# A fused two-block transformer kernel: third glu chunk ahead of k1, attention's last eight rounds two units later, its norm in three groups

**Profile.** The page is one execution under the profiler, slowest core; times in us unless marked ns, Lnnn a source line. Parts: engine busy times, 40 slices in busy tenths (PEclk is TensorE's granted clock), DMA queues, the critical chain, the costliest instruction groups (busy, mean ns, idle before and its releaser), DMA issues.

```text
span 761.8 us, 9087 instructions
## 1 busy us (share of the span) xinstructions
PE 736.0 (97%) x3430; PEld 597.5 (78%) x3430; DVE 483.4 (63%) x664; ACT 397.1 (52%) x521; POOL 174.5 (23%) x124
## 2 busy tenths in 40 slices
PE   5979999999999999999999999999999999999998
PEld 4868777777877888888888888877778888888886
DVE  4697785999967656555556354677746655653531
ACT  5544667575487455444445354569845455443330
POOL 1368899897700003000000000150001000000000
PEclk9989999999999999999999999999999999999999
DMA  9865444453536555655664656644334556455530
GB/s 292 227 189 165 154 158 160 150 192 128 186 131 247 194 166 169 197 187 170 199 198 142 218 164 195 208 141 149 111 111 160 171 166 196 167 190 192 195 138 28
DMA packets 81899, 131.44 MB, mean 173 GB/s; under 512 B 3888, under 2 KB 34632, under 8 KB 81856
## 3 DMA queue, kind: packets, MB, share of 16 engines
q1 hardware_dynamic: 81200, 129.25, 51.7%
q0 software_dynamic: 576, 1.35, 0.9%
q10 hardware_dynamic: 80, 0.26, 0.1%
HBM read 129.60 MB, written 1.25 MB: 172 GB/s over the span
## 4 chain that ended last, share of the span: by engine, by line
PE 73%; DVE 11%; ACT 9%; DMA 3%; issue 2%; POOL 1%; SPq 0%; ACTq 0%; DVEq 0%; POOLq 0%
PE acc L1535 22%; PE acc L1537 22%; PE acc L1536 22%; DVE aux L909 5%; PE aux L1216 4%; DMA raw<-w_in_dram 3%; ACT w_hi L556 3%; DVE w_lo L865 2%; PE aux L1259 1%; DVE gates L1046 1%; ACT conv L807 1%; POOL w_lo L541 0%; ACT L702 0%; ACT k_t L610 0%; DVE conv L1124 0%
## 5 line engine op out<-in xcount | busy, mean ns | idle before, releaser
L865 DVE TENSOR_TENSOR w_lo<-raw,w_hi 128x2048 fp32r<-128x2048 f32 x98 | 223.0, 2276 | 130.9 <-ACT w_hi L556 130.9
L556 ACT ACTIVATE w_hi<-raw 128x2048 fp32r<-128x2048 f32 (+1 forms) x119 | 225.7, 1899 | 144.6 <-PE acc L1537 133.4
L1535 PE MATMUL acc<-w_hi,h_hi 128*128 128x512 f32 x640 | 257.7, 403 | 7.7 <-DVE tok L920 4.4
L1537 PE MATMUL acc<-w_hi,h_lo 128*128 128x512 f32 x640 | 251.0, 392 | 0.0
L1536 PE MATMUL acc<-w_lo,h_hi 128*128 128x512 f32 x640 | 250.2, 391 | 0.0
L1535 PEld LDWEIGHTS acc<-w_hi,h_hi 128*128 128x128 f32 x640 | 121.1, 189 | 33.1 <-DVE tok L920 4.9
L1537 PEld LDWEIGHTS acc<-w_hi,h_lo 128*128 128x128 f32 x640 | 120.7, 189 | 26.4
L1536 PEld LDWEIGHTS acc<-w_lo,h_hi 128*128 128x128 f32 x640 | 121.0, 189 | 23.3
L541 POOL TENSOR_TENSOR w_lo<-raw,w_hi 128x2048 fp32r<-128x2048 f32 x21 | 96.7, 4604 | 4.7 <-ACT w_hi L556 4.7
L909 DVE SCALAR_TENSOR_TENSOR aux<-glu_t,vec_t,aux 128x256 f32<-128x256 f32 x232 | 94.3, 484 | 0.0
L446 POOL TENSOR_TENSOR rstd<-ms,nhalf 128x2 f32<-128x2 f32 x4 | 8.7, 2183 | 351.3 <-DVE ms L892 351.3
(11 more groups left out here) (218 smaller groups left out, 643.8 us busy)
## 6 DMA issues: line engine op xcount, KB each, us to landing
raw<-w_in_dram SPq DMA_DIRECT2D x30, 1024.0 KB, 5.2
raw<-w_down_dram SPq DMA_DIRECT2D x26, 1024.0 KB, 5.0
raw<-w_gate_up_dram SPq DMA_DIRECT2D x44, 512.0 KB, 4.7
raw<-w_up_dram SPq DMA_DIRECT2D x16, 1024.0 KB, 5.4
raw<-w_in_dram SPq DMA_DIRECT2D x16, 512.0 KB, 6.2
raw<-w_out_dram SPq DMA_DIRECT2D x8, 1024.0 KB, 5.1
raw<-w_proj_attn_dram SPq DMA_DIRECT2D x4, 1024.0 KB, 5.1
raw<-w_proj_conv_dram SPq DMA_DIRECT2D x4, 1024.0 KB, 5.1
```

The source lines that it names most:

```text
L556: nc.scalar.activation(w_hi[:, u % SPLIT, 0:nk, :], raw[:, u % RAW, 0:nk, :], ACT.Copy)\
L865: nc.vector.tensor_tensor(w_lo[:, u % SPLIT, 0:nk, :], raw[:, u % RAW, 0:nk, :], f(w_hi[:, u % SPLIT, 0:nk, :]), ALU.subtract).then_inc(w_ ...
L1535: nc.tensor.matmul(o, x_h, w_hi[:, slot, j, :], start=begin_, stop=False)
L1537: mm = nc.tensor.matmul(o, x_l, w_hi[:, slot, j, :], start=False, stop=end_)
```

**Starting point.**

| | before |
|---|---|
| median of three runs | 762.36 us (761.44 to 762.84) |
| profiled execution, its own time | 763.56 us |
| its span | 761.8 us |
| TensorE busy | 736.0 us (97%) |
| VectorE busy | 483.4 us (63%) |
| ScalarE busy | 397.1 us (52%) |
| GpSimd busy | 174.5 us (23%) |
| DMA | 131.44 MB, mean 173 GB/s |

**Task.**

```python
def first_block(x, ...):
    h = rms_norm(x, attn_norm_w[l])
    proj = h @ w_in[l]                                    # 1024 -> 7168 columns
    q, k, v, u, g = jnp.split(proj, splits, axis=-1)
    q = rms_norm(q.reshape(B, S, N_HEADS, 2, HEAD_DIM), q_norm_w[l])
    k = rms_norm(k.reshape(B, S, N_HEADS, 2, HEAD_DIM), k_norm_w[l])
    ...
    a = diff_attention(q[0], q[1], k[0], k[1], v, lam, rel_bias)  # softmax(q1 k1) - lam * softmax(q2 k2), then @ v
    a = rms_norm(a, subln_w[l]) * (1.0 - lam_init)        # per head, over 128 columns
    y_a = a.reshape(B, S, ATTN_WIDTH) @ w_proj_attn[l]
    u_a, u_b = jnp.split(u, 2, axis=-1)
    c = causal_depthwise_conv(u_a * jax.nn.sigmoid(u_b), conv_w[l], conv_b[l])   # 31 taps, 1024 channels
    c = jax.nn.silu(layer_norm(c, conv_ln_w[l], conv_ln_b[l]))
    y_b = c @ w_proj_conv[l]
    g_a, g_b = jnp.split(jax.nn.sigmoid(g + gate_b[l]), 2, axis=-1)
    x = x + (g_a * y_a + g_b * y_b) @ w_out[l]
    ...
```

**Change tried.** The third glu chunk `u(2)` takes the place of `k(1)` in the order of the weights, and `k(1)` the next one. The last eight attention rounds begin at units 18 to 25 instead of 16 to 23. The convolution's quotas become 11, 10 and 12 operations a unit for three ranges of units instead of 11, 8 and 13. The attention norm on GpSimd is done in three groups of rounds (8, 4, 4; at units 19, 26, 28) instead of two of 8 (19 and 26). The pairs of heads are turned at units 26 (two), 27 and 29 instead of 24, 25 and 28 (two), and the high and low parts of the last pair are made inside unit 29's channel norm, the low part between the two halves of the scaling. By the program's rules this gives: convolution operations done by the end of unit 16, 144 instead of 124; the last one in unit 26 and the channel norm at unit 27 as before.

```diff
--- before.py
+++ after.py
@@ -64,7 +64,7 @@
     k = lambda g: ("k", g, w["w_in"], D + CW * g, None, half, KT)
     v = lambda g: ("v", g, w["w_in"], 2 * D + CW * g, None, half, KT)
     u = lambda i: ("u", i, w["w_in"], 3 * D + 256 * i, D, half, KT)
-    out = [u(0), q(0), k(0), u(1), v(0), q(1), k(1), u(2), v(1), u(3)]
+    out = [u(0), q(0), k(0), u(1), v(0), q(1), u(2), k(1), v(1), u(3)]
     out += [("g", i, w["w_in"], 5 * D + CW * i, None, half, KT) for i in range(4)]
     out += [("pa", i, w["w_proj_attn"], CW * i, None, half, KT) for i in range(2)]
     out += [("pc", i, w["w_proj_conv"], CW * i, None, half, KT) for i in range(2)]
@@ -122,7 +122,7 @@
         low_no.append(counts[on_pool(u)])
 
 
-    ATT = [*range(8, 24)]
+    ATT = [*range(8, 16), *range(18, 26)]
     NA = 2 * H
 
 
@@ -133,7 +133,7 @@
     for i in range(4):
         avail[i] = end["u", i] + 1
     for s in range(NU + 1):
-        n = 11 if s < 9 else 8 if s < 17 else 13
+        n = 11 if s < 15 else 10 if s < 21 else 12
         pairs = sum(1 for i in range(4) if avail[i] <= s)
         quota[s] = max(0, min(n, 2 * TAPS * pairs - done_ops))
         done_ops += quota[s]
@@ -338,7 +338,7 @@
             return aux[:, 0:3:2, 0:k]
 
         SCORE_BANK, CONV_BANK = [0, 2], 1
-        A_BANK = [2, 2, 0, 3]
+        A_BANK = [2, 0, 0, 3]
 
         def conv_acc(ct):
             return aux[:, CONV_BANK, S * (ct % 2):S * (ct % 2 + 1)]
@@ -360,7 +360,8 @@
                 2 * (order + 1) + (4 if kind == "pc" else 0)
 
         QK = [(ch[0], ch[1]) for ch in chunks if ch[0] in ("q", "k")]
-        a_steps = {24: (0,), 25: (1,), 28: (2, 3)}
+        a_steps = {26: (0, 1), 27: (2,), 29: (3,)}
+        A_GROUPS = [(19, 0, 8), (26, 8, 12), (28, 12, 16)]
 
         def qk_bank(i, t):
 
@@ -484,19 +485,19 @@
                         power(rstd[:, st, :], ms[:, st, :], mean_sq, st + 1, rstd_ready)
                         if st == 2:
                             qk_epsilon(2)
-                for g in range(2):
-                    if s == ATT[8 * g + 7] + 4 - g:
-                        heads = slice(8 * g, 8 * g + 8)
-                        pool.wait_ge(a_squared, 8 * g + 8)
-                        pool.wait_ge(a_eps, g + 1)
+                for j, (at_, n0, n1) in enumerate(A_GROUPS):
+                    if s == at_:
+                        heads = slice(n0, n1)
+                        pool.wait_ge(a_squared, n1)
+                        pool.wait_ge(a_eps, j + 1)
                         nc.gpsimd.tensor_tensor(a_ms[:, heads], a_ss[:, heads], a_e[:, heads], ALU.add).then_inc(a_mean, 1)
-                        power(a_r[:, heads], a_ms[:, heads], a_mean, g + 1, a_pow)
-                        pool.wait_ge(a_kept, 8 * g + 8)
-                        pool.wait_ge(a_pow, g + 1)
+                        power(a_r[:, heads], a_ms[:, heads], a_mean, j + 1, a_pow)
+                        pool.wait_ge(a_kept, n1)
+                        pool.wait_ge(a_pow, j + 1)
                         for qb in range(2):
-                            at_ = a_tok[:, qb, CW * g:CW * (g + 1)].rearrange("p (a b) -> p a b", b=P)
+                            cols = a_tok[:, qb, P * n0 // 2:P * n1 // 2].rearrange("p (a b) -> p a b", b=P)
                             rr = a_r[:, heads].rearrange("p (a b) -> p b a", b=2)[:, qb, :]
-                            nc.gpsimd.tensor_tensor(at_, at_, spread(rr, P), ALU.mult).then_inc(a_scaled, 1)
+                            nc.gpsimd.tensor_tensor(cols, cols, spread(rr, P), ALU.mult).then_inc(a_scaled, 1)
                 for pair in range(3):
                     if s == ADDED[pair]:
                         pool.wait_ge(conv_done, 2 * TAPS * (pair + 1))
@@ -658,7 +659,7 @@
                         for j in range(2):
                             pair_high(m_hi, 2 * i + j, j, up_turned, 2 * i + j + 1, up_hi)
                 for at_, pairs in a_steps.items():
-                    if s == at_ + 1:
+                    if s == at_ + 1 and at_ != LN + 2:
                         for g in pairs:
                             if g == 0:
                                 act.wait_ge(gains_ready, 1)
@@ -768,10 +769,11 @@
                                              accum_out=a_ss[:, n:n + 1]).then_inc(a_squared, 1)
                         nc.scalar.activation(a_tok[:, qb, P * hd:P * (hd + 1)], aux[:, 3, 0:P], ACT.Copy)\
                             .then_inc(a_kept, 1)
-                        if n % 8 == 7:
-                            act.wait_ge(exped, 2 * n + 2)
-                            nc.scalar.activation(a_e[:, n - 7:n + 1], st_sum[:, n - 7:n + 1, 0], ACT.Square,
-                                                 scale=EPS ** 0.5).then_inc(a_eps, 1)
+                        for _, n0, n1 in A_GROUPS:
+                            if n == n1 - 1:
+                                act.wait_ge(exped, 2 * n + 2)
+                                nc.scalar.activation(a_e[:, n0:n1], st_sum[:, n0:n1, 0], ACT.Square,
+                                                     scale=EPS ** 0.5).then_inc(a_eps, 1)
                 if s == end["pc", 1]:
                     for g in (2, 3):
                         pair_high(y_hi, g, STAGE[g], mix_turned, g + 1, mix_hi)
@@ -799,6 +801,7 @@
                 if s == LN + 2:
                     act.wait_ge(ln_var, 1)
                     nc.scalar.activation(ln_r[:, :], ln_r[:, :], ACT.Sqrt).then_inc(ln_sd, 1)
+                    pair_high(y_hi, 3, A_BANK[3], a_turned, 4, a_hi, gains[:, 0:1])
                     for hf in range(2):
                         if hf:
                             split_high(s + 1 + LEAD)
@@ -944,6 +947,13 @@
                 nc.vector.tensor_tensor(y_lo[:, n, :], aux[:, n, 0:S], f(y_hi[:, n, :]), ALU.subtract)\
                     .then_inc(o2_lo, 1)
 
+            def a_low(g):
+                dve.wait_ge(a_hi, g + 1)
+                nc.vector.scalar_tensor_tensor(
+                    out=y_lo[:, 2 * g:2 * g + 2, :], in0=aux[:, A_BANK[g], :].rearrange("p (a b) -> p a b", a=2),
+                    scalar=gains[:, 0:1], in1=f(y_hi[:, 2 * g:2 * g + 2, :]), op0=ALU.mult,
+                    op1=ALU.subtract).then_inc(a_lo, 1)
+
             dve.wait_ge(vec_ready, 1)
             for kt in range(UK):
                 if kt % 2 == 0:
@@ -972,13 +982,9 @@
                         for j in range(2):
                             pair_low(m_hi, m_lo, 2 * i + j, j, up_hi, 2 * i + j + 1, up_lo)
                 for at_, pairs in a_steps.items():
-                    if s == at_ + 1:
+                    if s == at_ + 1 and at_ != LN + 2:
                         for g in pairs:
-                            dve.wait_ge(a_hi, g + 1)
-                            nc.vector.scalar_tensor_tensor(
-                                out=y_lo[:, 2 * g:2 * g + 2, :], in0=aux[:, A_BANK[g], :].rearrange("p (a b) -> p a b", a=2),
-                                scalar=gains[:, 0:1], in1=f(y_hi[:, 2 * g:2 * g + 2, :]), op0=ALU.mult,
-                                op1=ALU.subtract).then_inc(a_lo, 1)
+                            a_low(g)
                 if s == end["pc", 0] + 1:
                     for g in range(2):
                         pair_low(y_hi, y_lo, g, STAGE[g], mix_hi, g + 1, mix_lo)
@@ -1135,6 +1141,8 @@
                     for hf in range(2):
                         ch = conv[:, 4 * hf:4 * hf + 4, :]
                         nc.vector.tensor_tensor(ch, ch, again(ln_r[:, :], 4), ALU.mult).then_inc(ln_y, 1)
+                        if hf == 0:
+                            a_low(3)
                     for hf in range(2):
                         if hf:
                             split_low(s + 1 + LEAD)
@@ -1383,7 +1391,7 @@
                     channel_sum(conv, 0)
                 if s in a_steps:
                     for g in a_steps[s]:
-                        pe.wait_ge(a_scaled, 2 * (g // 2) + 2)
+                        pe.wait_ge(a_scaled, max(2, 2 * g))
                         claim([A_BANK[g]], a_lo, g + 1)
                         turn_pair(a_tok, g, A_BANK[g]).then_inc(a_turned, 1)
                 if s == end["pc", 1]:
```

**Estimate beforehand.** TensorE was taken to set the time (736.0 us of work in 761.8), so only idle time could be won: -3 + 0.5 + 0.5 = -2 us on 762.36, predicted 760.2 us, range 757.3 to 763.3.

**After the run.** The edit hardly moved the run time (-0.42%).

The changed kernel takes 758.80 us (median of six, 758.37 to 759.15) against 761.41 us (six, 761.06 to 762.84) for the kernel before. The medians lie 2.6 us apart. The recorded ratio, estimated from the single runs, is 0.9958, with a 95% interval of 0.9946 to 0.9969: 2.4 to 4.1 us, about 0.4%, faster.

A forecast was written before the change was run, and what follows sets the result against it.

The forecast's parts named there:

- fuller units 9 to 13: Units 9 to 13, given more convolution operations by the new quotas: a loss of 0.5 us.
- last head pair: Ahead of unit 30: wait of about 1.5 us for its low part, mostly eating unit 32's 1.16 us wait; costs 0.5 net.
- The main cause: 157 to 205 us: VectorE busy 47.2 of 48.0 us, convolution the load; 80 to 107 us has 6.1 us free.
- How much work moved: By end of unit 16, 144 convolution operations instead of 124: 20 x 0.39 = 7.8 us leaves VectorE's saturated stretch.
- How much of it came back: TensorE lost 2.4 us from 157 to 205 us and 1.5 from 107 to 157; about 3 of these 3.9 return.
- The rival that did not come: VectorE late to the channel norm delays unit 30 and those behind: 764.5 us; no own chance given, slower overall 0.20.

**Why the prediction was right.**

**The size and direction.** 2 us less had been forecast, and a time of 760.2 us, with a range of 757.3 to 763.3; the kernel took 758.80 us against 761.41, 2.6 us less by the medians, 2.83 us less by TensorE's unit starts from unit 8 to unit 32. The direction was right and the measured time lies in the range. The sum had been 3 us won, 0.5 lost to the fuller units 9 to 13, 0.5 lost by the last head pair; the traces give about 3.4, 0.45 and 0.1.

**The main cause.** The gain is VectorE's convolution brought forward by the new quotas, which the earlier third glu chunk makes possible. VectorE was busy 47.2 of 48 us from 157 to 205 us and had 6.1 us free from 80 to 107; TensorE's idle time in the full stretch went from 2.4 us to none. Two kinds of run show it. With nothing moved but VectorE relieved (29 of the 31 taps computed on 64 of 256 columns, which leaves that part of the convolution out, 2.19 instead of 4.40 us for eleven operations), the kernel before took 757.85 us (762.05 us with its taps whole; ratio 0.9952), and its units 8 to 32 169.44 instead of 172.99 us: the same few us, won from VectorE's load alone. With the same taps cut, the changed kernel took 169.76 us for these units, so with VectorE relieved the change has nothing left to win. And with only the old quotas put back into the changed kernel, units 8 to 32 took 173.48 us instead of 170.16, and the kernel 762.12 us, ratio to before 1.0001: the gain gone. About 1.5 us of that last difference is not VectorE's: with the old quotas GpSimd's sum of a finished pair of tiles (1.56 us) falls into unit 17 ahead of probabilities that TensorE waits for, and unit 17 takes 7.92 instead of 6.45 us. So VectorE's share in this comparison is 1.8 us, and that the earlier convolution is the gain rests more on the two runs with the taps cut. With neither the new quotas nor the new order, attention's shift is worth nothing (units 8 to 32 take 173.44 us against 172.99 before).

**How much work moved.** The prediction let 20 operations of 0.39 us, 7.8 us, leave the full stretch. By the program's list 144 instead of 124 operations are due by the end of unit 16. By TensorE's units VectorE lost 4.6 us of work in units 17 to 26 (65.5 to 60.9 us) and took on as much in units 9 to 13 (23.7 to 28.3 us): it began 74 instead of 60 operations in units 9 to 16, 14 more and not 20. The mechanism was right and this step too large.

**How much of it came back.** The prediction counted 3.9 us of TensorE's idle time between 107 and 205 us, expected 3 us back, and took off 0.5 us for the fuller units 9 to 13. TensorE's unit starts say 3.36 us from unit 8 to 28, all in one. Of that, 0.44 us is the turning of the last pair, four matmuls that moved from unit 28 to unit 29 and so won nothing; 2.92 us is idle time, 0.4 us more than the 2.5 forecast. This term was undersized by that much. The idle time in the profile is a floor, since the ends of matmuls are modelled at 0.39 us while they follow each other every 0.227 us, so a gap under about 0.16 us does not show. In units 25 to 28 the run with the taps cut took 1.6 us off TensorE's time in the kernel before, where the profile had listed 1.4 us of waits (0.5 and 0.9), of which 0.3 stayed.

**The fuller units 9 to 13.** 0.5 us had been set for them. Units 8 to 13 cost nothing (39.94 us in both), though VectorE's idle time in units 9 to 13 fell from 9.4 to 4.8 us. The price came in unit 14, a wait of 1.28 us for VectorE:

```profile
108.67 1.07 PE L1224 MATMUL aux<-ident,tok 128*128 128x128 f32 x8 [1.28 <-DVE probs L1022]
```

But most of it is not VectorE's. With four taps moved from unit 13 to unit 14 this wait went, and one of 1.2 us for ScalarE stood behind it, with 0.4 us gained. That one belongs to the third glu chunk, wherever it stands: its sigmoid among the exponentials of attention makes ScalarE load two tables, 1.28 us each. It stood in unit 16 before the change. So the step was right in size (0.4 to 0.45 us for 0.5, the larger figure from the old quotas put back) and had not seen that the other engine follows directly.

**The last head pair.** The forecast was a wait of about 1.5 us ahead of unit 30 which mostly eats the 1.16 us wait for the gates ahead of unit 32, net 0.5 us. Its own numbers give less: the low part at 224.2 less 1.1, TensorE there at 221.9, so a wait of 1.2 us, and next to nothing net. VectorE and TensorE of the changed kernel:

```profile
213.50 0.42 DVE L1137 TENSOR_SCALAR ln_r<-aux 128x256 f32<-128x256 f32 x1
214.40 1.75 DVE L1139 RECIPROCAL ln_r<-ln_r 128x256 f32<-128x256 f32 x1 [0.49 <-ACT ln_r L803]
216.19 1.22 DVE L1143 TENSOR_TENSOR conv<-conv,ln_r 128x1024 f32<-128x1024 f32 x1
217.33 0.74 DVE L952 SCALAR_TENSOR_TENSOR y_lo<-aux,gains,y_hi 128x512 fp32r<-128x512 f32 x1
217.99 1.21 DVE L1143 TENSOR_TENSOR conv<-conv,ln_r 128x1024 f32<-128x1024 f32 x1
...
226.66 1.28 DVE L1062 TENSOR_TENSOR gates<-acc,gates 128x512 f32<-128x512 f32 x2
```

```profile
218.13 0.50 PE L1543 MATMUL acc<-w_hi,y_hi 128*128 128x512 f32 x1 [1.22 <-DVE y_lo L952]
```

The low part ends at 218.07 and unit 30 starts at 218.13, after a wait of 1.22 us. The gates end at 227.94, and TensorE takes unit 32 at 229.16, with no wait. So a wait of 1.22 us came and the one of 1.16 us went. Units 29 to 32 took 23.97 us instead of 23.44, 0.53 us more, but 0.44 of these are the turning of the pair on TensorE, moved there out of unit 28. The pair's net cost is about 0.1 us. That the 0.53 matches the forecast 0.5 is chance: the step was oversized. The same pair without the new quotas added 0.40 us to these units, which is the turning and no more. The part placed ahead of both halves of the scaling instead gave back 0.34 us and no more, because the wait for the gates returned with 0.47 us: two chains, one to unit 30 and one to unit 32, lie within about 1 us of each other here.

**The rival that did not come.** VectorE late for the channel norm, 764.5 us, had been named as the strongest other way. In the changed kernel TensorE's wait for that norm's squares is 0.8 us, as before (0.9). Units 25 to 27, where attention now still runs, did grow by 1.3 us, to 21.5 us, and with the old quotas put back to 23.3, with waits of 0.6 us for ScalarE's a_tok and 1.1 us for VectorE's probs. So the new quotas hold this back; whether by the operations done before unit 17 or by 12 instead of 13 a unit at the end, no run tells apart.

**What to carry to other kernels.**

Where an engine off the critical path is full in one stretch and has room in the one before, moving its own work forward can be worth more than moving what waits for it: here 4.6 us of VectorE's work left the full stretch and the kernel won 2.8 us, while moving the waiting work alone gave nothing. Check such a reading by making the full engine's work cheap in the kernel before: that run gave 3.5 us here, a good guess at what relief can win. Before a wait is put down to one engine, look at what would be waited for next: behind 1.3 us for VectorE stood 1.2 us for ScalarE, and 0.4 us was left to win. When one rule sets several engines' places, as the quotas set GpSimd's sum here, putting it back tests them all at once. And when times are compared by unit, take out the work that changed units: 0.44 us of turning passed for a cost of the last pair.

**What the runs showed of the hardware.**

**The spread between runs, and the clock.** The kernel before took 760.39 to 763.73 us in twenty runs, and TensorE's records say where traces of the same program part. Ahead of unit 6, the first of the second glu chunk, TensorE waits for VectorE to take up the normed q, 4.4 us in the trace of before, 3.9 in that of the changed kernel, 2.5 in the one with four taps moved, which is the same program up to there. Up to the wait the granted clock was 1.00 in all three (40 to 47 us). After it, in the stretch from 52 to 57 us, of these three in turn:

```profile
52.00:57.00 5.00, 5.00 (x12) 3.94 (x13) 5.00 (x13) 0.00 (x0) 5.00 (x2) 0.50 0.23 53
```

```profile
52.00:57.00 5.00, 5.00 (x21) 4.02 (x20) 5.00 (x13) 0.97 (x2) 5.00 (x2) 0.67 0.46 137
```

```profile
52.00:57.00 5.00, 5.00 (x27) 4.21 (x26) 5.00 (x13) 1.27 (x2) 5.00 (x2) 1.00 0.49 157
```

After the wait of 4.4 us the clock stood at 0.50, the lower of its two levels (1.2 GHz), for this whole stretch, with 12 matmuls in it; after the wait of 2.5 us it stood at 1.00 (2.4 GHz), with 27. From the end of the wait to unit 8 the three took 14.8, 13.5 and 12.2 us. Unit 8 began 2.3 us earlier in the changed kernel's trace than in before's (64.44 and 66.74 us): 1.3 us of that lies behind the wait, at the lower clock, 0.5 us ahead of the first unit already (11.70 and 12.20 us), and 0.5 us between the two. In the third it began 3.8 us earlier (62.96), 2.6 of them behind the wait. Comparing single spans would have shown 5.2 us for a change worth about 3. What made the wait differ from run to run was not tried.

**Table loads with nothing behind them.** In the run with four taps moved to unit 14, the load at 105.55 us takes 1.28 us and the sigmoid starts at 106.84, with the load itself right behind the copy that ended at 105.53. The Trainium skill, in "ScalarE: Activation LUTs", section "What ACT_TABLE_LOAD costs", gives the load about 1283 ns, and the trace agrees (1.28 us). The same section of the Trainium skill adds about 1380 ns of drain for a switch of sets, which this trace does not show: the next instruction starts 0.01 us after the load's end.

**GpSimd beside VectorE.** GpSimd's scaling of the last round's probabilities took 2.44 us instead of 0.48 in the changed kernel:

```profile
183.29 0.48 POOL L514 TENSOR_SCALAR probs<-probs,st_mix 128x256 f32<-128x256 f32 x1 [2.23 <-DVE st_mix L1004]
...
197.37 2.44 POOL L514 TENSOR_SCALAR probs<-probs,st_mix 128x256 f32<-128x256 f32 x1 [4.73 <-DVE st_mix L1004]
```

VectorE ran a subtraction of two SBUF tiles (L868) from 197.19 to 199.47 us. GpSimd's operation ended at 199.81. Beside the taps, which read one operand in SBUF and one in PSUM, the same operation takes 0.48. The Trainium skill says in "SBUF — State Buffer", section "SBUF: two separate sides", that the pair of ports the two engines share is an exclusive lock, held for a whole instruction by whichever engine starts first, and that a VectorE operation with two SBUF inputs takes it against a GpSimd operation that reads SBUF. This one row agrees: GpSimd's operation ended 0.34 us after VectorE's. It cost nothing here, since TensorE asked for the result only at 201.83, but the change moved an attention round to where VectorE does the low parts, and a later step should count this.
